# A transformer block on eight cores: one change in six places of the schedule

## The chip, the cores and the metric

The kernel runs on 8 cores of one Trainium2 chip as one program. Each core has a TensorE (matrix products; PE in the trace), VectorE (DVE), ScalarE (ACT), GpSimd (POOL) and SyncE (SP, here only a queue of transfers), an on-chip memory (SBUF) and accumulators of eight banks (PSUM). The metric is the device time in microseconds of the slowest core.

## The reference

One block on a sequence of 2048 rows of 1024, in float32: a hybrid mixer, attention to 256 memory rows, and a gated feed-forward with a causal convolution, each behind a norm and followed by a normed residual sum. The parts that the change touches:

```python
def rmsnorm(x, g):
    return (_rms(x) * g.astype(jnp.float32)).astype(x.dtype)
def spatial_gating(u, v, g_v, w_s, b_s):
    v = rmsnorm(v, g_v)
    vc = v.reshape(bsz, seq // SG_CHUNK, SG_CHUNK, SG_GROUPS, SG_GROUP_DIM)
    w = jnp.where(mask[None], w_s, 0.0).astype(v.dtype)
    mixed = jnp.einsum('gij,bnjgc->bnigc', w, vc) + jnp.transpose(b_s)[None, None, :, :, None].astype(v.dtype)
    return u * mixed.reshape(bsz, seq, c)
# mixer: attention | linear recurrence | gating, each normed by itself
    mixed = jnp.concatenate([_rms(a_out), _rms(b_out), _rms(c_out)], axis=-1) * mix_norm.astype(jnp.float32)
    return mixed.astype(h.dtype) @ w_out
def conv_gated_ffn(h, w_up, conv_w, conv_b, w_down):
    z = causal_dwconv(h @ w_up, conv_w, conv_b)
    g, up = jnp.split(z, 2, axis=-1)
    return (jax.nn.gelu(g) * up) @ w_down          # D_FF = 2816
# the block, three times: x = x + rmsnorm(y, norm_post)
```

## The kernel before, in words

Each core owns 256 of the 2048 rows, and works channels by rows: a tile is 128 channels by up to 258 rows (256 and two of the row before, for the convolution). Every float32 product is three products of rounded parts (`products`, L165 to L169): high by high (L167), and the two of high by low. So each weight must be split after its transfer. The class `Weights` does that by units of 128x1024 (128x1408 for `w_down`): `load` on SyncE into one of a few raw buffers (L131; with three buffers, unit u waits until unit u-3 is split), `hi` on ScalarE (the rounded high part, L140), and the remainder `lo` on VectorE (L147) or `one` on VectorE or GpSimd (L154). The high and low parts lie in three slots; a cast into a slot waits until TensorE has used what was in it. Every engine has one instruction stream in an order written out by hand; semaphores release it.

The stages, in order. **Own projections** (`own_projections`, to about 94 us): the core's queries, keys, gating and recurrence inputs. The gating values `sv` are three tiles of 128 rows by 256 channels; their norm's factor `rt` (one per row) and the gain `gB`, spread over all partitions by a transfer, are multiplied onto them on VectorE (L683). A mixing matrix `wT` has a corner filled with zeros behind that (L685), TensorE does the gating product (L752), and VectorE evicts it with its bias added and multiplies by `su` (L692, L694). Beside this, `key(m)`, `value(t)` and resident weights `R_` are made.

**Attention** (`attention`, to about 505 us): the sequence is gone through in eight chunks of 256 rows (`it` 0 to 7), each in eight or nine slots, one per head `s`. In a slot, TensorE computes the scores, ScalarE a sigmoid of them (`leave`, L1142), VectorE a running product (`stick`, L1235), GpSimd the differences (`take`, L1052), TensorE turns them (L1377) and applies them to the values (L1394). Between these lie parts of other work: the norm and the projections of the next chunk (`N`, an instance of `ChunkNorm`, scaled in two halves by VectorE and GpSimd, L330; `h` casts L1129), and the recurrence (taps of its convolution L1283, gates L1092 to L1097, scans, the sum `usum` L1294). In the last chunk there is no next chunk to project, and the memory's keys are made instead: `W.hi` and `W.lo` of `w_kv` units, then the product `m`. In each slot of it `W.hi(act, s + 2)` stood behind the gates and ahead of the head's casts, and `W.lo(dve, s + 2)` ahead of the head's chain on VectorE. On SyncE the load of `own_head` (L1008), which waits for the last tap (`tapped`), stood ahead of the loads of units 6 to 9.

**After attention** (`after_attention`): the memory's values (`values(1)` to `values(3)`), the recurrence's carried state (a transfer of `input_d`), the mixer norm `NM` in two segments (attention, recurrence; the gating part comes normed) with `Normed` `H` (squares L190, average L200, reciprocal L213, scaling L234, cast L257); then `w_out`, a residual join `J1`, the queries, memory attention, `w_o`, the join `J2`, the up product (44 units, in each three of 24 products), convolution taps and gate, and `w_down` (8 output tiles, two units each). In a `Join`, TensorE averages squares, ScalarE takes the root (L1486), VectorE joins the sum tile by tile (L1490, L1492), ScalarE casts it (`J2.cast`, L1530), VectorE takes the remainder (L1496). TensorE starts the first three units as the tiles come (`first_three`), tile k of the join for all of them. One `Weights` object `W` with three raw buffers runs through all of `w_kv`, `w_out`, `w_q`, `w_o`, `w_up` and `w_down`, so the first `w_up` units are cast in the output loop of `w_o`, by this line, in which `BACK` is the first unit of `w_o`:

```python
for n in range(KD):
    W.hi(act, BACK + n + 3)
```

In the feed-forward GpSimd takes the remainders of the up product's units from 4 on; the last two, and all of `w_down`'s, VectorE. Each `w_down` tile is evicted and scaled by VectorE (L1974); at the end, with the last norm's reciprocal (L1976), each of five tiles is multiplied and added to the residual by VectorE (L1979, L1981), and three by GpSimd (L1996, L1998), and stored (L1642).

## Time and profile before

| | us |
|---|---|
| three runs | 881.05, 881.19, 888.2 (median 881.19) |
| the profiled execution | 881.18 |
| its span on core 6, the slowest | 879.56 |
| spans of cores 0 to 7 | 876.6, 869.5, 872.4, 872.3, 874.6, 872.4, 879.6, 875.3 |
| TensorE busy on core 6 | 782.8 |

All views are of core 6. A row of a timeline gives the start, the duration, the engine, the line, the operation with its output and inputs, and in brackets the idle time before it and what ended it. A row "x3" is three like instructions in a row; its duration runs from the first one's start to the last one's end. SyncE's rows are its queue: a row lasts from the issue until the last of its issues is through.

### The profile page before, as it was taken

What the parts mean: (1) busy time and instruction counts of PE and PEld (TensorE: products, weight loads), DVE (VectorE), ACT (ScalarE), POOL (GpSimd) and SP (SyncE); (2) the same over time, 40 slices, a digit from 0 to 9 for tenths busy, and PEclk for the clock granted to TensorE, in tenths of its full rate; (3) what the DMA queues carried; (4) which work ended last, traced back from release to release, by engine and by line L of the source; (5) the groups of instructions that cost most, each with busy time, mean ns of one, the idle gap of its engine ahead of it and who ended that gap; (6) DMA issues with size and microseconds to landing.
All of it is one profiled execution on the core that took longest, in us unless ns stands there. A gap on an engine that the chain in (4) does not pass through costs nothing. (4 is left out here: it accounts for less than half of the span.)

```text
span 879.6 us, 17933 instructions; the slowest of 8 cores (869.5 to 879.6 us)
## 1 busy us (share of the span) xinstructions
PE 782.8 (89%) x5678; PEld 734.4 (84%) x5678; DVE 586.8 (67%) x964; ACT 486.8 (55%) x898; POOL 331.8 (38%) x392
## 2 busy tenths in 40 slices
PE   4979799999999999999787788799888999997993
PEld 4979698989889898989677678798877999997993
DVE  5658467778788778887875656666567555656443
ACT  6664364757567575758475445454446566654330
POOL 0176252636354453626432100010205888880002
PEclk9998999999999999999798899999999999999997
DMA  8773201011100101012104254322332655564531
GB/s 237 230 172 69 73 1 49 1 38 37 25 26 1 49 2 49 2 49 73 49 25 121 73 192 146 126 91 73 114 118 86 191 178 186 185 196 155 177 97 48
DMA packets 33433, 83.79 MB, mean 95 GB/s; under 512 B 3504, under 2 KB 17072, under 8 KB 33344
## 3 DMA queue, kind: packets, MB, share of 16 engines
q1 hardware_dynamic: 32256, 81.60, 30.5%
q0 software_dynamic: 1088, 1.06, 0.6%
q8 instruction: 49, 0.80, 0.4%
q14 instruction: 40, 0.33, 0.1%
HBM read 79.49 MB, written 2.11 MB: 93 GB/s over the span
## 5 line engine op out<-in xcount | busy, mean ns | idle before, releaser
L140 ACT ACTIVATE all_res_whi<-all_res_raw 128x1024 fp32r<-128x1024 f32 (+1 forms) x100 | 110.3, 1107 | 83.5 <-PE PS L169 52.7
L167 PE MATMUL PS<-blk_h_hi,all_res_whi 128*128 128x258 f32 x480 | 140.6, 293 | 16.7 <-DVE blk_h_lo L1496 9.5
L168 PE MATMUL PS<-blk_h_lo,all_res_whi 128*128 128x258 f32 x480 | 137.8, 287 | 0.0
L169 PE MATMUL PS<-blk_h_hi,all_res_wlo 128*128 128x258 f32 x480 | 137.7, 287 | 0.0
L1235 DVE TENSOR_TENSOR_SCAN sb_stick<-sb_leave,sb_start 128x514 f32<-128x514 f32 (+1 forms) x71 | 93.1, 1311 | 25.7 <-ACT sb_leave L1142 20.8
L167 PEld LDWEIGHTS PS<-blk_h_hi,all_res_whi 128*128 128x128 f32 x480 | 93.1, 194 | 19.9 <-issue 19.7
L154 POOL TENSOR_TENSOR all_res_wlo<-all_res_raw,all_res_whi 128x1024 fp32r<-128x1024 f32 x40 | 96.1, 2403 | 23.9 <-ACT all_res_whi L140 18.7
L1048 POOL COPY sb_left<-sb_stick 128x2 f32<-128x2 f32 (+1 forms) x71 | 17.6, 248 | 210.8 <-DVE sb_stick L1235 210.8
L168 PEld LDWEIGHTS PS<-blk_h_lo,all_res_whi 128*128 128x128 f32 x480 | 93.8, 195 | 0.2
L169 PEld LDWEIGHTS PS<-blk_h_hi,all_res_wlo 128*128 128x128 f32 x480 | 93.4, 195 | 0.0
L167 PE MATMUL PS<-all_h_h,all_res_kw_hi 128*128 128x256 f32 x256 | 74.7, 292 | 1.9 <-ACT sb_u L1094 1.2
L147 DVE TENSOR_TENSOR all_res_wlo<-all_res_raw,all_res_whi 128x1024 fp32r<-128x1024 f32 x44 | 56.2, 1283 | 29.7 <-ACT all_res_whi L140 29.6
L169 PE MATMUL PS<-all_h_h,all_res_kw_lo 128*128 128x256 f32 x256 | 72.4, 283 | 0.0
L168 PE MATMUL PS<-all_h_h,all_res_kw_hi 128*128 128x256 f32 x256 | 72.4, 283 | 0.0
L1052 POOL TENSOR_TENSOR sb_take<-sb_stick 128x512 f32<-128x512 f32 (+1 forms) x71 | 70.8, 997 | 0.4 <-POOL sb_left L1048 0.4
L167 PE MATMUL PS<-all_res_vw_hi,all_h_h 128*128 128x512 f32 x128 | 51.9, 405 | 5.5 <-PEq L91 2.8
L167 PE MATMUL PS<-tail_big_ah,all_res_whi 128*128 128x256 f32 x176 | 51.7, 294 | 5.5 <-DVE all_res_wlo L154 4.5
L168 PE MATMUL PS<-all_res_vw_lo,all_h_h 128*128 128x512 f32 x128 | 51.7, 404 | 0.0
L169 PE MATMUL PS<-all_res_vw_hi,all_h_h 128*128 128x512 f32 x128 | 51.6, 403 | 0.0
L167 PEld LDWEIGHTS PS<-all_h_h,all_res_kw_hi 128*128 128x128 f32 x256 | 48.9, 191 | 2.8 <-issue 2.5
L169 PE MATMUL PS<-tail_big_ah,all_res_wlo 128*128 128x256 f32 x176 | 50.4, 286 | 0.0
L168 PE MATMUL PS<-tail_big_al,all_res_whi 128*128 128x256 f32 x176 | 50.2, 285 | 0.0
(331 smaller groups left out, 2470.0 us busy)
## 6 DMA issues: line engine op xcount, KB each, us to landing
all_res_raw<-w_up SPq DMA_DIRECT2D x44, 512.0 KB, 4.4
all_res_raw<-w_down SPq DMA_DIRECT2D x16, 704.0 KB, 4.9
all_res_raw<-w_kv SPq DMA_DIRECT2D x16, 512.0 KB, 4.3
all_x_x<-xT SPq DMA_DIRECT2D x7, 1024.0 KB, 7.4
all_res_raw<-w_out SPq DMA_DIRECT2D x8, 512.0 KB, 3.9
all_res_raw<-w_q SPq DMA_DIRECT2D x8, 512.0 KB, 3.6
all_res_raw<-w_o SPq DMA_DIRECT2D x8, 512.0 KB, 3.4
own_w_raw<-w_own SPq DMA_DIRECT2D x6, 512.0 KB, 6.7
```

The source lines that it names most:

```text
L140: self.nc.scalar.activation(hi, self.raw[u % self.RAW][:, 0:n], ACT.Copy).then_inc(self.hi_ready, 1)
L147: (ops or self.nc.vector).tensor_tensor(lo, self.raw[u % self.RAW][:, 0:n], f32(hi), ALU.subtract).then_inc(self.ready, 1)
L154: ops.tensor_tensor(lo, self.raw[u % self.RAW][:, 0:n], f32(hi), ALU.subtract).then_inc(self.ready, 1)
L167: nc.tensor.matmul(out, wh, xh, start=start, stop=False)
L168: nc.tensor.matmul(out, wh, xl, start=False, stop=False)
L169: return nc.tensor.matmul(out, wl, xh, start=False, stop=stop)
L1048: nc.gpsimd.tensor_copy(left[0:n, slots[g][1], 0:q].unsqueeze(2), stick[0:n, g % 2, 0:q, 0:1])\
L1052: nc.gpsimd.tensor_tensor(take[0:n, g % 2, 0:q], stick[0:n, g % 2, 0:q, 1:], stick[0:n, g % 2, 0:q, 0:CH], ALU.subtract).then_inc(weighed, 1)
L1235: nc.vector.tensor_tensor_scan(flat(stick[:, g % 2]), flat(leave[:, g % 2]), flat(start), 1.0, ALU.mult, ALU.add)\
```

## The change

- *Gating.* VectorE's three scalings by factor and gain become three ScalarE copies scaled by the factor alone, between `key(1)` and `key(2)`; the gain becomes a column of the constants and a scalar operand of the eviction, whose bias stays. The transfer of `gB` is dropped, and the reciprocal moves ahead of `key(1)` on VectorE.
- *Last chunk of attention.* The casts and remainders of `w_kv` units move to the end of each slot's head work on their engines; the gates of its first slot move behind the `h` casts; VectorE's half of the last chunk's norm scaling moves ahead of the recurrence; `w_kv` units 6 to 9 load ahead of the own head.
- *Mixer norm.* Root, inverse, scaling and cast of the attention segment are done apart from those of the recurrence, between parts of the memory's values; all its scalings are VectorE's.
- *Feed-forward weights.* A second `Weights` object `F` takes `w_up` and `w_down`, with seven raw buffers: four in the space of the memory's keys and values, free behind memory attention, and the three of `W`. Its casts are up to eight units ahead at the start, and GpSimd takes the first two remainders of `w_down` too.
- *Last tiles.* The eight `w_down` tiles keep to their own half banks of PSUM; VectorE scales, normalises and adds five of them from there. ScalarE copies three (0, 2, 4) with their gain for GpSimd.

```diff
--- before.py
+++ after.py
...
+    def __init__(self, nc, S, raw, whi, wlo, tag="w", free=None):
...
+            elif free and self.first_free:
+                act.wait_ge(self.first_free[0], self.first_free[1] + free[0])
...
-    def on_pool(self, pool):
-        for k in range(self.ON_VECTOR, self.last):
-            self.scale(pool, self.nc.gpsimd, k, self.pool_scaled)
-    def on_vector(self, dve):
-        for k in range(KD + 2):
-            if k < self.ON_VECTOR:
+    def on_vector(self, dve, k0=0, k1=KD):
...
+                act.wait_ge(sv_inv, 1)
+                for t in range(VT):
+                    nc.scalar.activation(sv[:, t], sv[:, t], ACT.Copy, scale=rt[:, t:t + 1]).then_inc(sv_normed, 1)
...
-                key(1)
                 dve.wait_ge(sv_rooted, 1)
                 nc.vector.reciprocal(rt[:, :], rt[:, :]).then_inc(sv_inv, 1)
-                dve.wait_ge(sv_inv, 1)
-                dve.wait_ge(sg_in, 48)
-                for i in range(VT):
-                    nc.vector.scalar_tensor_tensor(out=sv[:, i], in0=sv[:, i], scalar=rt[:, i:i + 1], in1=gB[:, :],
-                                                   op0=ALU.mult, op1=ALU.mult).then_inc(sv_normed, 1)
+                key(1)
+                dve.wait_ge(sg_in, 32)
...
-                        nc.vector.tensor_tensor(mixed[rows, m], PS[rows, GATE_BANK[m][half], 0:T], bB[rows, m], ALU.add).then_inc(biased, 1)
+                        nc.vector.scalar_tensor_tensor(out=mixed[rows, m], in0=PS[rows, GATE_BANK[m][half], 0:T],
+                                                       scalar=column(C, "sg_norm", m)[rows], in1=bB[rows, m],
+                                                       op0=ALU.mult, op1=ALU.add).then_inc(biased, 1)
...
-                sp.wait_ge(tapped, (CONV - 1) * LT * NC)
-                sp.dma_start(own_head, A["own_head"]).then_inc(own_head_in, 16)
                 for n in range(6, KU + 6):
+                    if n == KU + 2:
+                        sp.wait_ge(tapped, (CONV - 1) * LT * NC)
+                        sp.dma_start(own_head, A["own_head"]).then_inc(own_head_in, 16)
                     W.load(sp, A["w_kv"][n])
...
-                    if s == 0:
+                    if s == 0 and it != NC - 1:
                         gates(g)
...
+                    if (it, s) == (NC - 1, 0):
+                        gates(g)
...
-                    if it == NC - 1:
-                        W.hi(act, s + 2)
...
+                    if it == NC - 1:
+                        W.hi(act, s + 2)
...
-                    if it == NC - 1:
-                        W.lo(dve, s + 2)
...
+                    if it == NC - 1:
+                        W.lo(dve, s + 2)
+                    if prep(g, 8) == NC:
+                        N.scale(dve, nc.vector, 0, NC - 2)
...
-                    if prep(g, 8) is not None:
+                    if prep(g, 8) not in (None, NC):
                         N.scale(dve, nc.vector, 0, prep(g, 8) - 2)
...
         n, w, v = KD * T, MT * T, LT * T + 4
+        turn_of = [(KD + 2 * VG + 3 * KD + i) % 3 for i in range(3)]
+        F = Weights(nc, S, [B["raw_ffn"][:, i] for i in range(4)] + W.raw, [W.whi[i] for i in turn_of], [W.wlo[i] for i in turn_of],
+                    tag="f", free=(W.used, ATTENDED))
...
-            return PS[:, 2 + n % 2, 0:OWN]
+            return PS[:, (2, 3, 5, 6)[n % 4], n // 4 * OWN:(n // 4 + 1) * OWN]
...
-                for name, units in (("w_out", KD), ("w_q", KD), ("w_o", KD), ("w_up", U), ("w_down", 2 * KD)):
-                    for u in range(units):
+                for name in ("w_out", "w_q", "w_o"):
+                    for u in range(KD):
                         W.load(sp, A[name][u])
+                sp.wait_ge(summed, XK * XH)
+                for u in range(U + 2 * KD):
+                    if u == 4:
+                        sp.wait_ge(W.ready, ATTENDED)
+                    F.load(sp, A["w_up"][u] if u < U else A["w_down"][u - U])
...
+                NM.root(act, slice(0, 1))
+                values(1)
+                W.hi(act, KU + 7)
                 for n in range(LT):
                     act.wait_ge(done, n + 1)
                     NM.square(mix[:, PAIRS + n], PAIRS + n)
-                values(1)
-                NM.root(act)
+                H.cast(act, 0, PAIRS)
                 W.hi(act, KU + 8)
+                NM.root(act, slice(1, 2))
                 values(2)
-                H.cast(act)
+                W.hi(act, OUT + 1)
+                H.cast(act, PAIRS, KD)
                 W.hi(act, OUT + 2)
                 values(3)
...
                 J2.root(act)
-                W.hi(act, UP + 3)
+                F.hi(act, 3)
                 J2.cast(act)
...
-                W.hi(act, UP + 5)
+                F.hi(act, 5)
                 J2.factor_root(act)
-                W.hi(act, UP + 6)
+                F.hi(act, 6)
                 table(ACT.Gelu_apprx_tanh)
+                F.hi(act, 8)
...
-                    W.hi(act, UP + u + 5)
+                    F.hi(act, min(u + 5, DOWN + 3))
...
-                    W.hi(act, DOWN + 2 * n + 4)
-                    act.wait_ge(W.used, DOWN + 2 * n + 2)
+                    F.hi(act, DOWN + 2 * n + 4)
+                    act.wait_ge(F.used, DOWN + 2 * n + 2)
                     nc.scalar.activation(sq[:, n, own], down_bank(n), ACT.Square).then_inc(squared, 1)
+                    if n in last_on_pool:
+                        act.wait_ge(J2.restored, n + 1)
+                        nc.scalar.activation(mix[:, n, own], down_bank(n), ACT.Copy, scale=column(C, "ffn_post", n)).then_inc(copied, 1)
...
-                W.lo(dve, KU + 5)
+                W.lo(dve, KU + 6)
+                NM.invert(dve, slice(0, 1))
...
+                W.lo(dve, KU + 7)
+                H.on_vector(dve, 0, PAIRS)
                 W.lo(dve, KU + 8)
+                NM.invert(dve, slice(1, 2))
                 values(2)
-                H.on_vector(dve)
+                W.lo(dve, OUT + 1)
+                H.on_vector(dve, PAIRS, KD)
                 W.lo(dve, OUT + 2)
                 values(3)
...
-                J2.on_vector(dve, W, UP + 3)
...
-                W.lo(dve, UP + 4)
+                F.lo(dve, 4)
...
-                    if u >= U - 2:
-                        W.one(dve, nc.vector, UP + u + 2)
...
-                        W.one(dve, nc.vector, DOWN + u)
-                    dve.wait_ge(J2.restored, n + 1)
-                    dve.wait_ge(squared, n + 1)
-                    nc.vector.tensor_scalar(mix[:, n, own], down_bank(n), column(C, "ffn_post", n), None, ALU.mult).then_inc(copied, 1)
+                        F.one(dve, nc.vector, DOWN + u)
                 dve.wait_ge(rooted, 1)
                 nc.vector.reciprocal(R[:, 0, own], R[:, 0, own]).then_inc(inverted_last, 1)
                 dve.wait_ge(inverted_last, 1)
                 for i, k in enumerate(last_of[0]):
-                    nc.vector.tensor_tensor(mix[:, k, own], mix[:, k, own], R[:, 0, own], ALU.mult).then_inc(shrunk, 1)
+                    nc.vector.scalar_tensor_tensor(out=down_bank(k), in0=down_bank(k), scalar=column(C, "ffn_post", k), in1=R[:, 0, own],
+                                                   op0=ALU.mult, op1=ALU.mult).then_inc(shrunk, 1)
                     dve.wait_ge(shrunk, i + 1)
-                    nc.vector.tensor_tensor(x[:, k, own], x[:, k, own], mix[:, k, own], ALU.add).then_inc(added, 1)
+                    nc.vector.tensor_tensor(x[:, k, own], down_bank(k), x[:, k, own], ALU.add).then_inc(added, 1)
...
-                H.on_pool(pool)
...
                 J2.on_pool(pool)
-                for u in range(UP + 4, DOWN):
-                    W.one(pool, nc.gpsimd, u)
+                for u in range(4, DOWN + 2):
+                    F.one(pool, nc.gpsimd, u)
...
-                def values(g):
+                def values(g, between=None):
                     if g >= 3:
                         pe.wait_ge(kv_lo, KU + MT * (g - 1))
-                    memory_value_products(nc, pe, W, [value_bank(g, t) for t in range(MT)], mem_hi, mem_lo)
-                values(1)
-                NM.average(pe)
+                    memory_value_products(nc, pe, W, [value_bank(g, t) for t in range(MT)], mem_hi, mem_lo, between)
+                values(1, lambda: NM.average(pe, slice(0, 1)))
...
+                NM.average(pe, slice(1, 2))
                 values(3)
...
+                first_three(J2, F, up_bank, lambda: J2.freed(pe, KD), PS[:, 7])
...
-                    else:
-                        pe.wait_ge(copied, n - 1)
+                    elif n >= 4:
+                        pe.wait_ge(squared, n - 3)
+                        pe.wait_ge(copied, len([k for k in last_on_pool if k <= n - 4]))
...
-                         ("vh", [P, MT, D], F32R, UV + 2 * KD * MEM))
+                         ("vh", [P, MT, D], F32R, UV + 2 * KD * MEM), ("raw_ffn", [P, 4, UNIT], F32, UV))
...
```

## Rows read from the trace of the kernel before

**Rows 1.** The page, busy time: engine, us, share, instructions.

```profile
PE 782.8 (89%) x5678; PEld 734.4 (84%) x5678; DVE 586.8 (67%) x964; ACT 486.8 (55%) x898; POOL 331.8 (38%) x392
```

**Rows 2.** TensorE's waits, core 6: line, releaser, total us, times, longest.

```profile
PE PS L167 <- DVE all_res_ktl L1247: 6.6, 2, 4.9
PE PS L752 <- DVE own_w_wT L685: 5.0, 1, 5.0
...
PE PS L167 <- DVE all_res_wlo L154: 4.5, 2, 3.6
PE PS L167 <- POOL all_res_wlo L154: 4.2, 2, 3.4
...
PE PS L167 <- DVE all_res_wlo L147: 2.8, 2, 2.5
...
PE PS L200 <- ACT blk_sq L190: 2.5, 1, 2.5
```

**Rows 3.** VectorE's timeline ahead of the gating: start, us, line, operation.

```profile
59.32 5.76 DVE L683 SCALAR_TENSOR_TENSOR own_w_sv<-own_w_sv,own_rt,own_w_gB 128x256 f32<-128x256 f32 x3 [0.17 <-DVE own_rt L679]
```

**Rows 4.** Windows behind the gating's wait: busy us by engine, granted clock, DMA.

```profile
65.70:71.20 5.50, 5.48 (x26) 5.50 (x27) 3.35 (x9) 4.57 (x7) 3.19 (x2) 0.50 0.17 44
71.20:75.50 4.30, 4.30 (x25) 4.30 (x25) 4.13 (x4) 0.42 (x1) 4.10 (x2) 0.62 0.00 0
```

**Rows 5.** ScalarE's timeline, end of the first stage.

```profile
86.36 3.30 ACT L581 ACTIVATE all_h_h<-all_x_x,columns 128x256 fp32r<-128x256 f32 x8
```

**Rows 6.** SyncE's queue in the last chunk: issues with their waits.

```profile
434.23 5.25 SPq L131 DMA_DIRECT2D all_res_raw<-w_kv  x3
...
463.47 28.37 SPq L131 DMA_DIRECT2D all_res_raw<-w_kv  x7
```

**Rows 7.** ScalarE's timeline, last chunk: idle before, releaser in brackets.

```profile
464.50 0.47 ACT L1092 ACTIVATE sb_r<-PS,columns 128x256 f32<-128x256 f32 x1 [6.14 <-DVE all_usum L1294]
...
468.49 1.06 ACT L140 ACTIVATE all_res_whi<-all_res_raw 128x1024 fp32r<-128x1024 f32 x1 [2.66 <-DMA all_res_raw<-w_kv]
```

**Rows 8.** Windows, last chunk: an undisturbed slot, a disturbed one.

```profile
446.70:451.00 4.30, 4.30 (x37) 4.26 (x37) 3.74 (x6) 4.24 (x7) 0.00 (x0) 1.00 0.00 0
...
464.70:478.00 13.30, 8.00 (x42) 7.40 (x41) 5.99 (x8) 6.13 (x15) 4.83 (x8) 0.74 0.70 198
```

**Rows 9.** VectorE's timeline, convolution's taps of the last chunk.

```profile
421.30 3.36 DVE L1283 SCALAR_TENSOR_TENSOR sb_xc<-att_xr,columns,sb_xc 128x256 f32<-128x256 f32 x3
```

**Rows 10.** GpSimd's timeline, the same stretch.

```profile
420.83 2.35 POOL L330 TENSOR_TENSOR all_x_x<-all_x_x,att_R 128x1024 f32<-128x1024 f32 x1
```

**Rows 11.** ScalarE's timeline, ahead of the join before the feed-forward.

```profile
651.16 1.05 ACT L140 ACTIVATE all_res_whi<-all_res_raw 128x1024 fp32r<-128x1024 f32 x1
652.50 0.51 ACT L1530 ACTIVATE blk_h_hi<-all_mix_mix,columns 128x258 fp32r<-128x258 f32 x1 [0.28 <-DVE all_mix_mix L1492]
```

**Rows 12.** VectorE's timeline inside that join.

```profile
655.72 0.48 DVE L1496 SCALAR_TENSOR_TENSOR blk_h_lo<-all_mix_mix,columns,blk_h_hi 128x258 fp32r<-128x258 f32 x1
656.12 1.22 DVE L147 TENSOR_TENSOR all_res_wlo<-all_res_raw,all_res_whi 128x1024 fp32r<-128x1024 f32 x1
```

**Rows 13.** TensorE's timeline, first products of the feed-forward.

```profile
653.81 0.36 PE L167 MATMUL PS<-blk_h_hi,all_res_whi 128*128 128x258 f32 x1 [3.12 <-DVE blk_h_lo L1496]
654.01 0.28 PE L168 MATMUL PS<-blk_h_lo,all_res_whi 128*128 128x258 f32 x1
654.13 0.28 PE L169 MATMUL PS<-blk_h_hi,all_res_wlo 128*128 128x258 f32 x1
```

**Rows 14.** The page, costliest groups: GpSimd's weight remainders in the feed-forward.

```profile
L154 POOL TENSOR_TENSOR all_res_wlo<-all_res_raw,all_res_whi 128x1024 fp32r<-128x1024 f32 x40 | 96.1, 2403 | 23.9 <-ACT all_res_whi L140 18.7
```

**Rows 15.** ScalarE's timeline, first cast of a `w_down` unit.

```profile
787.15 1.38 ACT L140 ACTIVATE all_res_whi<-all_res_raw 128x1408 fp32r<-128x1408 f32 x1 [2.83 <-DMA all_res_raw<-w_down]
```

**Rows 16.** VectorE's timeline in the last tiles.

```profile
872.79 0.94 DVE L1979 TENSOR_TENSOR all_mix_mix<-all_mix_mix,blk_R 128x256 f32<-128x256 f32 x1
...
874.70 0.43 DVE L1981 TENSOR_TENSOR blk_x<-blk_x,all_mix_mix 128x256 f32<-128x256 f32 x1
```

More of the change, by code:

```diff
@@ L120, in __init__ @@
         self.to, self.unit_at, self.cast, self.rest, self.taken = [], [], 0, 0, 0
+        self.first_free = free
     def load(self, sp, src, to=None):
@@ L235, in scale, with cast @@
             .then_inc(done, 1)
-    def on_pool(self, pool):
-        for k in range(self.ON_VECTOR, self.last):
-            self.scale(pool, self.nc.gpsimd, k, self.pool_scaled)
-    def on_vector(self, dve):
-        for k in range(KD + 2):
-            if k < self.ON_VECTOR:
+    def on_vector(self, dve, k0=0, k1=KD):
+        for k in range(k0, k1 + 2):
+            if k < min(k1, self.last):
                 self.scale(dve, self.nc.vector, k, self.scaled)
-            if k >= 2:
+            if k >= k0 + 2:
                 self.rest(dve, k - 2)
-    def cast(self, act):
-        for k in range(KD):
+    def cast(self, act, k0=0, k1=KD):
+        for k in range(k0, k1):
             if k >= self.last:
                 act.wait_ge(*self.given[1:])
-            elif k < self.ON_VECTOR:
+            else:
                 act.wait_ge(self.scaled, k + 1)
-            else:
-                act.wait_ge(self.pool_scaled, k + 1 - self.ON_VECTOR)
             self.nc.scalar.activation(self.hi[:, k], self.to[:, k, 0:self.n], ACT.Copy, scale=column(self.C, self.gain, k))\
@@ L812, in _, with memory_value_products @@
                 part(7)
-def memory_value_products(nc, pe, W, banks, hi, lo):
+def memory_value_products(nc, pe, W, banks, hi, lo, between=None):
     n = KD // 2
@@ L825, in memory_value_products @@
         last.then_inc(W.used, 1)
+        if half == 0 and between:
+            between()
 def attention(nc, PS, C, A, B, M, decay_d, input_d):
```

45 lines of the change are left out of this document (20 added, 25 removed).

## Prediction

> **What bounds the kernel now.** I first read busy time by engine: TensorE is busy 89% of the span, so an edit counts only where it fills TensorE's idle time or keeps its clock up [rows 1]. Next the waits of TensorE, by the instruction that ended them. Those that the change touches are the gating's 5.0 us, the memory keys' 6.6, the mixer norm's 2.5 and 2.5, and in the feed-forward 3.6 (VectorE) and 3.4 (GpSimd) [rows 2]. An idle stretch also costs afterwards: the windows behind the gating wait show a granted clock of 0.50, then 0.62, though TensorE is busy throughout [rows 4]. So I walked the timelines of the other engines back from each wait to the instruction that is late, and asked what is late next. The sum goes against the profiled execution: 879.56 us of span plus 1.62 outside it make 881.18, and the median is 881.19. All moments are those of the kernel before; core 6 is its slowest.
>
> **Gating scale at eviction: gains 7 (5 to 8.5).** Three VectorE scalings, 128x256, take 5.76 us, as GpSimd works beside them; TensorE waits for the small fill queued behind them [rows 2, 3]. They become three ScalarE copies. Eight copies of that shape took 3.30 us, 0.41 each [rows 5], so three take 1.25; with the reciprocal moved ahead of a key they end near 59.3, before TensorE is free at 60.7. They delay ScalarE's next square, and so GpSimd, by 0.65 us at most. The transfer of the gain's broadcast disappears; the gain becomes an operand of four evictions, which makes them 0.05 us longer (0.48 with one more operand against 0.43) [rows 12, 16]. Removed are the wait of 5.0 us and what half clock added, about 2.1 in the gating (5.5 us at 0.50) and 1.7 in the product behind it [rows 4]: 8.8 on TensorE. Next late is VectorE's end of the stage, behind the last value product, which comes 7.5 earlier. I take 7; 5 is the wait alone, 8.5 nearly all of it.
>
> **Last chunk: gains 9.5 (5 to 12).** SyncE issues three loads of `w_kv` from 434.23 and the next only from 463.47, as the load of the own head stands ahead of them in the queue and waits for the convolution [rows 6]. ScalarE therefore waits 2.66 us for the weights, casts at 468.49, and TensorE stands 4.9 us [rows 2, 7]. The slot from 464.7 takes 13.3 us, 8.0 of them TensorE work at a mean clock of 0.74; an undisturbed slot takes 4.3 [rows 8]. With four loads put ahead of the own head's wait the cast doesn't wait. But ScalarE at 464.50 had first waited 6.14 us for the recurrence's sum from VectorE [rows 7]. That wait stays, about 1 us shorter, because the remainders (1.2 us) now stand behind head work. The slot's product starts near 465.7 instead of 471.7: 6.0. In the slots behind it, each cast (1.05) moved behind the head work lets the head's chain start that much earlier, and the half clock behind the waits there goes in part: 3.5, together 9.5. ScalarE's own work in slots 1 to 8, about 42 of 51 us, is the floor that holds the gain under 12; the DMA wait of 2.66 and about as much half clock alone are the 5. What is delayed: the memory products wait for casts that now stand later in the same slot. TensorE reaches them at its end, so I cost this at nothing, and at 1 us a slot if that cover is gone (inside the 5).
>
> The last norm scaling moves ahead of the convolution's taps on VectorE. There it meets GpSimd's own half: the first tap began as GpSimd's 2.35 us began, and the three taps took 3.36, against 0.48 each for such an instruction elsewhere [rows 9, 10, 12]. The scaling's end, near 424.4 if blocked and 422.6 if not, is needed only when TensorE ends its projection at 428.9: nothing either way. The taps behind the scaling shift by 1.2 us, with the same cover.
> By the Trainium skill, "SBUF — State Buffer", section "Who interferes with whom", a VectorE instruction with two SBUF inputs and a GpSimd instruction that reads SBUF exclude each other for a whole instruction, which speaks against this place; [rows 9, 10] agree, and the sum is the same by either.
>
> **Mixer norm in two parts: gains 2.5 (1 to 4).** TensorE stood 2.5 us for the squares of the recurrent part, which wait for a transfer, and 2.5 for the first weight remainder behind the norm's chain [rows 2]. Now the attention half is averaged between the halves of a value product and the other after the next product, so both waits can go: 5. But VectorE has the same work to do before the output product, plus three scalings that were GpSimd's (0.43 each). Advancing its queue by hand gives the first output tile 5.4 us earlier and the second 3.3, since that one then waits for the last value remainder. Half clock behind this new wait would take 1.7 back. I take 2.5.
>
> **Join before the feed-forward: loses 4.2 (3.4 to 6).** The weight object for `w_out`, `w_q`, `w_o` now ends after 40 units. So the casts in the output loop for units beyond it, `W.hi(BACK+n+3)` at n=6 and 7, do nothing, and likewise the remainders. `F.hi(3)` casts three units, where one was left, ahead of the first `J2.cast`; that one started at 652.50 behind one cast of 1.05 [rows 11]. Two more make it 654.4. On VectorE `F.lo(3)` stands inside the join at k=3, where one remainder takes 1.22 us [rows 12]; three take 3.7, and TensorE's first product now needs the first two of them, where it needed none. It starts near 659.9 instead of 653.81 [rows 13], an idle of 9 us. The join's last split comes 1.9 + 2.4 = 4.3 later; TensorE, with a backlog, ends the three tiles at 669.4 instead of 666.0 at full clock: 3.4. If half clock lasts as long as behind the gating wait, 10 us [rows 4], the loss is 6; I take a third of that extra, 4.2, as the product waits for the join in any case. GpSimd and SyncE are not delayed: these first loads are issued 20 us ahead.
>
> **Feed-forward: gains 1.45 at its start (0 to 3), 0.8 in the middle, 7.1 at its end (3.5 to 8).** At the start TensorE stood 3.4 us for GpSimd's remainder of unit 6, whose cast stood behind two bases on ScalarE [rows 2]. It now stands ahead, but unit 8's cast, ahead of the loop too, waits for TensorE to end unit 5 with the bases queued behind it (1.1 us), and a gap of about 1.9 is left at unit 8. In the middle GpSimd's remainder, 2.40 us [rows 14], against 24 products at 0.12 us, 2.9 per unit [rows 13], is close behind TensorE, so seven buffers free only short waits for transfers. At the end ScalarE waited 2.83 us for `w_down` [rows 15], VectorE's remainder came late and TensorE stood 3.6 [rows 2]; half clock behind it cost 1.7, and two waits of 0.9 followed. With loads four units further ahead, and GpSimd doing the first two remainders (3.3 us each, an estimate by 2.40 times 1408/1024), all these go: 7.1. Other cores stood only 1.5 to 2.4 us there and gain 3.5 to 5.
>
> **Last tiles: gain 1.3 (0.5 to 2).** VectorE's instructions take 0.94 beside GpSimd's and 0.43 alone, and its five pairs end at 875.1 [rows 16]. Reading PSUM, a pair should take 0.48 + 0.43 and some 0.1 of issue all along, which ends them at 873.2; GpSimd's three tiles end near 873. The output stores follow the slower. Eight evictions go and three ScalarE copies come, both under the last products. If VectorE still met GpSimd, the gain would be 0.3.
> By the same section of the Trainium skill, a VectorE instruction with at most one SBUF input does not contend, and both new ones have one; [rows 16] show only the case with two.
>
> **The sum.** 7 + 9.5 + 2.5 − 4.2 + 1.45 + 0.8 + 7.1 + 1.3 = 25.5 on core 6, to 855.7 with what lies outside the span. Core 0, three us shorter before, gains 2 to 3.5 less at the feed-forward's end and comes to about 856.7. I predict 857.
>
> **Rivals.** (a) Less comes back: ScalarE, not the loads, binds the last chunk (5), the gating gains 5 and the join costs 6, which is 8.3 less: 865, up to 871 with the low ends elsewhere. For it speaks that ScalarE's wait of 6.14 us stays; against it, that it was idle for 9 of 51 us there. (b) More: all half clock in the last chunk goes (13), the gating gains 8.5, the norm 4 and the feed-forward's start 3: 881.2 − 33.5 = 848. For it: most windows of low clock lie behind waits that go. (c) It doesn't do what it says: the seven buffers fill no faster, as each unit still passes ScalarE's cast and one remainder in turn, so the feed-forward's end gains only 1.5 and its start nothing: 864. The 2.83 us wait was for a transfer, which speaks against it. (d) Slower: the 9 us idle in the join puts TensorE at half clock, and VectorE, short of time there, lets it idle again at each unit, so the clock stays down through the feed-forward. Each us of half clock costs 0.5; from 50 us of it the gain is gone, and over all 112 us of the up product it costs 56: 912. Against it: the longest low stretch in the trace is 10 us.
>
> **Chances.** My sum 0.6, (a) 0.15, (b) 0.12, (c) 0.10, (d) 0.03. The range, 845 to 871, holds all but (d) and the outer ends of (a) and (b). One per cent is 8.8 us, about what can be told from no change: faster is below 872.4 (0.88), the far end of (a) and (c) with several low ends together lies within it (0.09), slower 0.03.
>
> **What would show it.** No wait ahead of the gating, clock 1.00 from 61 to 75; four loads of `w_kv` ahead of the own head's and no cast in the last chunk ended by a transfer; two average groups in the mixer norm; three casts in a row between the last root and the join, three remainders inside it, and TensorE idle for 9 us there; a first `w_down` product with no wait; pairs of 0.48 and 0.43 at the end. The likeliest errors are the last chunk, whose slots I advanced, and the join, if the clock stays down longer than in the rows.

## The result, and the profile after

The changed kernel takes 854.93 us (median of five runs; before, measured beside it, 885.53). The ratio of the two is 0.9706, with a 95% interval of 0.9651 to 0.9761. One of the five runs (896.32) and one further down (901.42) had the cores of a die at a lower clock and count in no ratio. The profiled execution took 854.9 us; its spans lie between 852.0 and 853.4, so the cores now end within 1.4 us of each other, where they differed by 10. 857 was predicted, and the slowest core's span fell by 26.2 (from 879.6 on core 6 to 853.4 on core 4) where 25.5 was forecast for core 6. But the terms did not all come out as forecast.

To compare terms, I read six moments in TensorE's timeline on every core: its first product in attention (on core 6 at 93.95 before, 86.13 after), the end of its work ahead of the last chunk's value projection (417.94, 411.82), the fold of the heads, the first product of the queries, the first of `w_o`, and its last. Core 6 is shown, as before.

| stretch | forecast | core 6 | median of 8 cores |
|---|---|---|---|
| to attention's start (gating) | 7 | 7.8 | 7.1 |
| attention, to the last chunk | 0 | −1.7 | −1.5 |
| last chunk, to the fold | 9.5 | 13.7 | 10.7 |
| values of the memory and `w_out` (mixer norm) | 2.5 | 0.7 | 0.8 |
| `w_o` to TensorE's end (join −4.2, feed-forward 9.4) | 5.2 | 5.7 | 2.7 |
| behind TensorE's end (last tiles) | 1.3 | 0.8 | 1.0 |
| whole span | 25.5 | 27.5 | 20.8 |

The stretch from the queries to `w_o` is left out (0.4 on core 6). The 5.7 on core 6 are made of 1.4 in `w_o` itself, where a stretch of half clock went, −5.6 from there to the up product's unit 3, which is the first behind the join, and 10.0 from unit 3 to TensorE's end. In the medians the last two are −5.1 and 7.3.

The page, busy time, is that of core 4, now the slowest. On core 6 TensorE is busy for 773.7 us, 9.1 less than in [rows 1], as fewer products ran at half clock (mean granted clock 0.961 before, 0.968 after):

```profile
PE 774.7 (91%) x5678; PEld 727.6 (85%) x5678; DVE 571.4 (67%) x952; ACT 489.3 (57%) x904; POOL 336.6 (39%) x393
```

TensorE's waits on core 6 (line, releaser, total, times, longest). Of [rows 2] the gating's wait is gone, the memory keys' has shrunk from 6.6 to 0.6, and one of 9.6 us is new:

```profile
PE PS L171 <- DVE all_res_wlo L150: 13.9, 5, 9.6
...
PE PS L171 <- DVE all_x_vl L1811: 1.9, 1, 1.9
...
PE PS L171 <- POOL all_res_wlo L158: 1.8, 1, 1.8
...
PE PS L171 <- DVE all_res_ktl L1246: 0.6, 1, 0.6
```

**Gating.** ScalarE's timeline, and the windows from TensorE's gating on. The three copies take 1.31 us and end at 58.9; TensorE runs on at a granted clock of 1.00, where [rows 4] had 0.50 and 0.62:

```profile
57.62 1.31 ACT L563 ACTIVATE own_w_sv<-own_w_sv,own_rt 128x256 f32<-128x256 f32 x3
```

```profile
60.00:64.00 4.00, 4.00 (x37) 4.00 (x36) 2.17 (x6) 3.49 (x7) 4.00 (x3) 1.00 0.48 141
64.00:68.00 4.00, 4.00 (x32) 3.90 (x31) 3.83 (x4) 1.35 (x3) 3.86 (x4) 1.00 0.34 121
```

**Last chunk.** SyncE's queue and ScalarE. The own head's load now follows the `w_kv` loads up to unit 9; ScalarE still waits 5.21 us for the recurrence's sum (6.14 before [rows 7]), and its cast starts without a wait:

```profile
428.84 32.07 SPq L132 DMA_DIRECT2D all_res_raw<-w_kv  x7
461.00 0.38 SPq L1008 DMA_DIRECT2D att_xr<-own_head  x1
```

```profile
456.08 0.47 ACT L1091 ACTIVATE sb_r<-PS,columns 128x256 f32<-128x256 f32 x1 [5.21 <-DVE all_usum L1297]
...
458.04 1.07 ACT L143 ACTIVATE all_res_whi<-all_res_raw 128x1024 fp32r<-128x1024 f32 x1
```

VectorE's and GpSimd's halves of the norm scaling meet: GpSimd's runs from 414.71 to 417.08, VectorE's, which takes 1.23 us alone, lasts until 418.18:

```profile
415.18 3.00 DVE L326 TENSOR_TENSOR all_x_x<-all_x_x,att_R 128x1024 f32<-128x1024 f32 x1
418.09 1.66 DVE L1286 SCALAR_TENSOR_TENSOR sb_xc<-att_xr,columns,sb_xc 128x256 f32<-128x256 f32 x3
```

```profile
414.71 2.37 POOL L326 TENSOR_TENSOR all_x_x<-all_x_x,att_R 128x1024 f32<-128x1024 f32 x1
```

**Join.** ScalarE, VectorE and TensorE. Three casts stand ahead of the first `J2.cast`, three remainders inside the join, and TensorE is idle for 9.58 us; [rows 11 to 13] had one, one and 3.12:

```profile
628.90 2.94 ACT L143 ACTIVATE all_res_whi<-all_res_raw_ffn 128x1024 fp32r<-128x1024 f32 x3
631.74 0.50 ACT L1533 ACTIVATE blk_h_hi<-all_mix_mix,columns 128x258 fp32r<-128x258 f32 x1
```

```profile
635.30 3.49 DVE L150 TENSOR_TENSOR all_res_wlo<-all_res_raw_ffn,all_res_whi 128x1024 fp32r<-128x1024 f32 x3
```

```profile
638.01 0.55 PE L171 MATMUL PS<-blk_h_hi,all_res_whi 128*128 128x258 f32 x1 [9.58 <-DVE all_res_wlo L150]
```

**Feed-forward.** GpSimd's remainder of unit 8 waits 3.83 us for its cast, which leaves TensorE the 1.8 us above. At the end ScalarE's first `w_down` cast waits for TensorE's slot, no longer for a transfer [rows 15], and TensorE goes over to `w_down` without a pause:

```profile
665.44 2.36 POOL L158 TENSOR_TENSOR all_res_wlo<-all_res_raw_ffn,all_res_whi 128x1024 fp32r<-128x1024 f32 x1 [3.83 <-ACT all_res_whi L143]
```

```profile
766.13 1.38 ACT L143 ACTIVATE all_res_whi<-all_res_raw_ffn 128x1408 fp32r<-128x1408 f32 x1 [0.79 <-PE PS L173]
```

```profile
771.49 0.29 PE L173 MATMUL PS<-blk_h_hi,all_res_wlo 128*128 128x258 f32 x1
771.61 0.28 PE L171 MATMUL PS<-tail_big_ah,all_res_whi 128*128 128x256 f32 x1
```

**Last tiles.** VectorE's pairs take 0.48 and 0.42 while GpSimd works beside them, where [rows 16] had 0.94:

```profile
842.48 0.48 DVE L1997 SCALAR_TENSOR_TENSOR PS<-PS,columns,blk_R 128x256 f32<-128x256 f32 x1
843.07 0.42 DVE L2000 TENSOR_TENSOR blk_x<-PS,blk_x 128x256 f32<-128x256 f32 x1
```

### The profile page after: what moved, and what is told of

The parts are those of the page before. It is cut to its first block and busy times, and to the rows that moved or that the text cites. A ratio compares the mean times of both kernels' runs of the same rounds, so it can differ in the third digit from the quotient of the medians.

```text
span 853.4 us, 17911 instructions; the slowest of 8 cores (852.0 to 853.4 us)
## 1 busy us (share of the span) xinstructions
PE 774.7 (91%) x5678; PEld 727.6 (85%) x5678; DVE 571.4 (67%) x952; ACT 489.3 (57%) x904; POOL 336.6 (39%) x393
## 5 line engine op out<-in xcount | busy, mean ns | idle before, releaser
L1047 POOL COPY sb_left<-sb_stick 128x2 f32<-128x2 f32 (+1 forms) x71 | 13.1, 184 | 206.9 <-DVE sb_stick L1236 206.9
L143 ACT ACTIVATE all_res_whi<-all_res_raw 128x1024 fp32r<-128x1024 f32 (+1 forms) x64 | 69.4, 1086 | 30.2 <-PE PS L173 29.7
L158 POOL TENSOR_TENSOR all_res_wlo<-all_res_raw_ffn,all_res_whi 128x1024 fp32r<-128x1024 f32 (+1 forms) x24 | 59.3, 2472 | 13.4 <-ACT all_res_whi L143 12.4
L143 ACT ACTIVATE all_res_whi<-all_res_raw_ffn 128x1024 fp32r<-128x1024 f32 (+1 forms) x36 | 41.1, 1148 | 36.7 <-PE PS L173 36.7
L150 DVE TENSOR_TENSOR all_res_wlo<-all_res_raw,all_res_whi 128x1024 fp32r<-128x1024 f32 x40 | 49.0, 1228 | 19.3 <-ACT all_res_whi L143 19.0
L1520 POOL TENSOR_TENSOR blk_sq<-blk_sq 128x258 f32<-128x258 f32 x8 | 4.9, 643 | 121.3 <-DVE blk_h_lo L1499 121.3
L1380 PE MATMUL PS<-ident,sb_take 128*128 128x128 f32 (+1 forms) x270 | 41.1, 272 | 10.8 <-POOL sb_take L1051 10.8
```

Source lines behind the costliest of these rows:

```text
L143: self.nc.scalar.activation(hi, self.raw[u % self.RAW][:, 0:n], ACT.Copy).then_inc(self.hi_ready, 1)
L150: (ops or self.nc.vector).tensor_tensor(lo, self.raw[u % self.RAW][:, 0:n], f32(hi), ALU.subtract).then_inc(self.ready, 1)
L158: ops.tensor_tensor(lo, self.raw[u % self.RAW][:, 0:n], f32(hi), ALU.subtract).then_inc(self.ready, 1)
L1047: nc.gpsimd.tensor_copy(left[0:n, slots[g][1], 0:q].unsqueeze(2), stick[0:n, g % 2, 0:q, 0:1])\
L1380: last = nc.tensor.transpose(bank[:, k, r * P:r * P + n], take[0:n, g % 2, r, k * P:(k + 1) * P], C["ident"][0:n, 0:n])
L1520: self.nc.gpsimd.tensor_tensor(self.sq[:, k], self.sq[:, k], self.sq[:, k + 1], ALU.add).then_inc(self.paired, 1)
```

## The experiments

Three sets ran, each on a chip of its own, and these granted TensorE different clocks. On the chip of the result and in the first set no core shows a window at 0.81; in the second set a core spends 12 to 92 us at it, in the third 72 to 137 (the last section has rows). So times are compared within a set, and between sets only by stretches of the timeline that ran at like clocks. In the first set the runs of one kernel lie up to 12 us apart, more than most of its differences, so these too are read from stretches of the profiled runs. Where no other kernel is named, the changed kernel's stretches are those of the result's profiled run.

**The join's casts back in the output loop** (first set).

```diff
                 for n in range(KD):
                     W.hi(act, BACK + n + 3)
+                    F.hi(act, n - 5)
...
                     W.lo(dve, BACK + n + 3)
+                    F.lo(dve, n - 5)
```

> The changed kernel, with the first two `w_up` units cast and split in the output loop of `w_o` again (units 0 and 1 of `F`, at n=6 and 7). Theory, the join's term: TensorE's 9.6 us wait ahead of the first `w_up` product falls to about 3.1 and the low clock behind it shortens, so some 6 us come back: 849 (848 to 851) against 854.9. Rival, the idle is only moved: ScalarE and GpSimd reach units 4 to 8 no earlier, the wait at unit 8 grows from 1.8 to 5 or more, and the time stays above 853.

Its four runs took 851.79 (the profiled one), 852.4, 860.88 and 860.89 us, so the totals don't tell it from the changed kernel. TensorE's waits in it (core 2): the 9.6 us are gone, and 3.1 is the longest left at the remainders.

```profile
PE PS L171 <- DVE blk_h_lo L1499: 7.7, 4, 3.1
...
PE PS L171 <- DVE all_res_wlo L150: 5.1, 4, 3.1
```

Counted from the end of `w_o`, the first `w_up` product starts 6.5 us sooner than in the changed kernel on every core, the first of unit 3 4.6 sooner (median; 4.2 to 5.6), and the first `w_down` product 3.1 sooner (2.7 to 4.0). So the join's own price is 4.6 us: of the 6.5, the changed kernel's backlog makes up 1.9 in the three tiles of the join. The other 1.5 fall behind unit 8. Both kernels wait 1.77 us there (core 2), and behind that wait this kernel's clock is at half for 3.4 us, the changed kernel's at 1.00. Why was not settled. The two windows (this kernel's first; the granted clock stands third from the end):

```profile
665.90:669.30 3.40, 3.40 (x19) 3.40 (x18) 0.82 (x2) 0.40 (x1) 3.20 (x2) 0.50 0.60 161
```

```profile
667.90:671.30 3.40, 3.39 (x28) 3.40 (x29) 1.68 (x5) 1.29 (x3) 3.19 (x2) 1.00 0.51 154
```

The theory is confirmed in kind, at half the size that I had expected after reading the trace. The rival's mechanism fell, as the wait at unit 8 did not grow; its bound of 853 decides nothing, with two runs on either side.

**The mixer norm in one part** (first set): the orders of before on ScalarE, VectorE and TensorE, and GpSimd's three scalings.

```diff
-                values(1, lambda: NM.average(pe, slice(0, 1)))
-                values(2)
-                NM.average(pe, slice(1, 2))
+                values(1)
+                NM.average(pe)
+                values(2)
                 values(3)
```

> The changed kernel with the mixer norm in one part as before, GpSimd's three scalings included. The prediction's term: 2.5 us slower, 857.4 (856 to 859). Rival, from the two traces, where the start of the queries' product moved no more against the start of the values' product than by 0 to 0.7: the wait at the second output tile and the low clock behind it had taken it all back, so the time is 854 to 855.6.

855.21 us in the profiled run (857.09 in the median of four). From the values' product to the queries' it took 0.3 us less than the changed kernel in the median of the cores (between 2.6 less and 2.5 more). TensorE waits 2.53 us at the first output tile again, and no longer 1.9 at the second: the first output product comes 1.9 us later than in the changed kernel, and 2.2 of it come back behind it (medians). The wait for the squares, 2.5 in [rows 2], is 0.2 here on core 6, so it is not the split that removed it. The spread of the cores goes with the clock: the changed kernel takes 54.1 us for this stretch on core 1, with 0.5 us of it at half clock, and 56.8 on core 0, with 8.0. The rival holds: this part is worth nothing that these runs can tell.

```profile
512.98 0.36 PE L171 MATMUL PS<-blk_h_hi,all_res_whi 128*128 128x258 f32 x1 [2.53 <-DVE all_res_wlo L150]
```

**The gating's scale on VectorE again** (first set).

```diff
-                act.wait_ge(sv_inv, 1)
-                for t in range(VT):
-                    nc.scalar.activation(sv[:, t], sv[:, t], ACT.Copy, scale=rt[:, t:t + 1]).then_inc(sv_normed, 1)
...
+                for i in range(VT):
+                    nc.vector.scalar_tensor_tensor(out=sv[:, i], in0=sv[:, i], scalar=rt[:, i:i + 1], in1=gB[:, :],
+                                                   op0=ALU.mult, op1=ALU.mult).then_inc(sv_normed, 1)
```

> The changed kernel with the gating's scale and gain on VectorE again. The prediction's term: 7 us slower, 862 (860 to 863.5), TensorE waiting 5 us ahead of the gating and at half clock for some 10 us behind it. Rival, part of it is given back in attention, where the trace of the changed kernel shows a low clock window (3.4 us) that before had not: 5 to 6 slower, 860 to 861.

861.54 us in the profiled run (869.71 and 873.82 in two others). Attention starts 6.6 us later (median), the last chunk 4.8 later, and the span ends 4.9 later: some 1.8 us come back in attention. That is the rival. TensorE's wait:

```profile
PE PS L748 <- DVE own_w_wT L681: 5.0, 1, 5.0
```

**The own head's load ahead again** (first set).

```diff
+                sp.wait_ge(tapped, (CONV - 1) * LT * NC)
+                sp.dma_start(own_head, A["own_head"]).then_inc(own_head_in, 16)
                 for n in range(6, KU + 6):
-                    if n == KU + 2:
-                        sp.wait_ge(tapped, (CONV - 1) * LT * NC)
-                        sp.dma_start(own_head, A["own_head"]).then_inc(own_head_in, 16)
                     W.load(sp, A["w_kv"][n])
```

> The changed kernel with SyncE's load of the own head ahead of `w_kv` units 6 to 9 again; the casts stay behind head work. Theory, the loads: the cast of the unit loaded behind the convolution's wait ends late again, TensorE waits some 5 us at that key product and runs at half clock behind it: 5 to 9 us slower, 860 to 864. Rival, the order of the casts carries the last chunk's gain, as ScalarE is its floor: under 2 us slower, below 857.

855.05 us in the profiled run (855.7 in the median of four); the last chunk takes 0.2 us more (median; from 1.6 less to 2.5 more). My theory fell. The loads resume at 454.79, not at 463.47 [rows 6]. Of these 8.7 us, 6.4 are the earlier start of the chunk (411.58, before 417.94); within the chunk they come only 2.3 sooner. The cast waits 0.83 us, but it now stands behind the head's casts, so no head work waits with it, and the chunk's time shows none of it:

```profile
428.61 7.86 SPq L132 DMA_DIRECT2D all_res_raw<-w_kv  x3
454.35 0.34 SPq L1006 DMA_DIRECT2D att_xr<-own_head  x1
454.79 23.75 SPq L132 DMA_DIRECT2D all_res_raw<-w_kv  x8
```

```profile
458.74 1.06 ACT L143 ACTIVATE all_res_whi<-all_res_raw 128x1024 fp32r<-128x1024 f32 x1 [0.83 <-DMA all_res_raw<-w_kv]
```

**The casts ahead again** (second set), with the gates of the first slot; and **the whole chunk undone** (second set), by this, the edit above and the scaling's old place.

```diff
-                    if s == 0 and it != NC - 1:
+                    if s == 0:
                         gates(g)
...
+                    if it == NC - 1:
+                        W.hi(act, s + 2)
                     p = part(g)
...
+                    if it == NC - 1:
+                        W.lo(dve, s + 2)
                     p = part(g)
```

> The changed kernel with the last chunk's casts and remainders of `w_kv` ahead of the head's work again, and the gates of its first slot ahead of the `h` casts; `w_kv` units 6 to 9 still load ahead of the own head. Theory, the order of the casts carries the last chunk's gain, since the order of the loads alone turned out to be worth nothing: 6 to 11 us slower, 861 to 866. Rival, either of the two is enough, as early loads also let the casts run early: under 3 us slower, below 858.

> The changed kernel with all of the last chunk's edits undone (casts, gates, loads, place of the norm scaling). The prediction's term: 9.5 us slower, 864.4. By the two traces (median of the cores 10.9, core 6 13.7 from the last chunk's start to the fold): 865 to 869. Rival, a part of it is given back behind the chunk, since the mixer norm's first part waits for a transfer that doesn't depend on it: 861 to 863.

Their medians of four runs are 867.8 and 870.92 us. The last chunk takes 8.6 us more than in the changed kernel with the casts and remainders ahead (median; 6.3 to 9.4 by core), and 11.7 more with all undone (9.2 to 13.1). Beside the kernels with four raw buffers and with the last tiles evicted, which ran in the same set and keep the chunk as changed, it is 7.2 to 7.6 and 10.4 to 10.6. So the order of casts, remainders and gates carries the chunk. Loads and scaling together, which were not undone apart here, are worth another 3.2 (1.9 to 3.7) while the casts stand ahead; with the casts behind, the loads gave 0.2 above. TensorE's waits with the casts ahead show where: at the first slot 5.2 (3.1 in the changed kernel), and at the additions 3.0 again.

```profile
PE PS L171 <- DVE sb_vs L1253: 5.2, 1, 5.2
...
PE PS L1395 <- DVE all_h_acc L1271: 3.0, 2, 2.8
```

Both kernels then take 2.5 to 2.8 us less than the changed kernel from the values to the queries, the second rival's place. That is the clock again: five cores of the changed kernel have 8 us of half clock there, most cores of these two about 1 or less. Beside the two kernels of the same set the difference is between 0.0 and 1.4 us in the medians. So the rival is not borne out.

**Only the casts ahead** (third set): `W.hi` moved as above, `W.lo` left behind the head.

> The changed kernel with only ScalarE's casts of the last chunk ahead of the head's work again; VectorE's remainders stay behind it. Theory, ScalarE is the chunk's floor and the place of the casts carries it: 5 to 8 of the 8 us that casts and remainders together cost from the chunk's start to the fold. Rival, the remainders (1.2 us each, ahead of the running product that GpSimd and TensorE wait for) carry it: 3 or less for the casts alone.

870.3 us (median of four). The chunk takes 4.3 us more (3.3 to 5.9) than in the changed kernel beside it. Neither expectation holds: ScalarE's casts are about half of the 7.2 to 8.6. That the remainders and the first slot's gates are the other half follows by difference, from two chips, and was not run.

**Four raw buffers instead of seven** (second set) and **the first two `w_down` remainders on VectorE** (third set).

```diff
-        F = Weights(nc, S, [B["raw_ffn"][:, i] for i in range(4)] + W.raw, ...
+        F = Weights(nc, S, [B["raw_ffn"][:, i] for i in range(4)], ...
```

```diff
+                    if u >= U - 2:
+                        F.one(dve, nc.vector, u + 2)
...
-                for u in range(4, DOWN + 2):
+                for u in range(4, DOWN):
                     F.one(pool, nc.gpsimd, u)
```

> The changed kernel with four raw buffers for the feed-forward's weights (those in the space of the memory's keys and values) instead of seven. Theory, depth matters only where transfers run late: 0.8 us of the prediction's middle and at most half of the end's 7 come from buffers five to seven, the rest from GpSimd's remainders and the separate cast order: 855.5 to 859. Rival, the end's 7 us is the buffers' alone: 861 to 863, with ScalarE's first `w_down` cast waiting for its transfer again.

> The changed kernel with the first two remainders of `w_down` on VectorE again. The seven buffers gave about 1 us, so the feed-forward's end (7 us on core 6, 3.5 to 5 on others) must come from elsewhere. Theory: from these remainders, which stood behind VectorE's evictions and taps, so 2 to 4 us slower than the changed kernel beside it. Rival: from the transfers that four buffers and the early casts bring forward, so under 1 us slower.

With four buffers (858.65 us) TensorE has no wait at `w_down` on any core, and ScalarE's first `w_down` cast still waits for TensorE and not for its transfer:

```profile
769.62 1.38 ACT L143 ACTIVATE all_res_whi<-all_res_raw_ffn 128x1408 fp32r<-128x1408 f32 x1 [0.79 <-PE PS L173]
```

From the first `w_up` product to TensorE's end this kernel takes 1.2 us more than the changed kernel (median), which ran on another chip; beside the kernel with the last tiles evicted, of the same set and with seven buffers, it takes 0.4 less. So buffers five to seven gave nothing that these runs can tell. The rival fell, and of the theory the 0.8 us for the middle is not borne out.

With the remainders on VectorE (865.0 us, 863.73 for the changed kernel beside it) TensorE waits 0.9 to 1.6 us for them at `w_down` on every core, which it doesn't in the changed kernel (core 6):

```profile
778.04 0.39 PE L171 MATMUL PS<-tail_big_ah,all_res_whi 128*128 128x256 f32 x1 [1.05 <-DVE all_res_wlo L158]
```

From the up product's unit 40 to `w_down` it takes 1.2 us more (1.1 to 1.8 by core), but from the first `w_up` product to TensorE's end only 0.3 (median, from 1.5 less to 1.6 more). So GpSimd's two remainders are worth about 1 us, which is the rival's bound and not the theory's 2 to 4. Whether the rest of the end's gain comes from the fourth buffer, the casts' order or the evictions that went was not tried.

**The last tiles evicted again** (second set).

```diff
-                    nc.vector.scalar_tensor_tensor(out=down_bank(k), in0=down_bank(k), scalar=column(C, "ffn_post", k), in1=R[:, 0, own],
-                                                   op0=ALU.mult, op1=ALU.mult).then_inc(shrunk, 1)
+                    nc.vector.tensor_tensor(mix[:, k, own], mix[:, k, own], R[:, 0, own], ALU.mult).then_inc(shrunk, 1)
```

> The changed kernel with the last tiles evicted by VectorE again, GpSimd's being 2, 4 and 7. The prediction's term: 1.3 us slower, 856.2. By the traces of core 6, where the time behind TensorE's end fell from 14.0 to 13.1: 0.8 slower, 855.7. Rival, SyncE's eight stores and their landing set the end and the tiles none of it: no difference, 854.9.

860.84 us (median of four). Behind TensorE's end it takes 1.0 us more than the changed kernel, and 1.2 more than the two other kernels of its set that keep the last tiles as changed (medians): the term holds.

**The changed kernel again, and a better one** (third set). The second has the join's two lines from above, and casts one unit earlier in the feed-forward's loop:

```diff
-                    F.hi(act, min(u + 5, DOWN + 3))
+                    F.hi(act, min(u + (6 if u >= 2 else 5), DOWN + 3))
```

> The changed kernel itself, on the chip of the three kernels beside it, for comparison with them: 854.9 as before, if this chip's cores run alike; up to 858 if one of its dies shows a clock nearer 0.955 than 0.967, as in the second set of runs.

> The changed kernel with the first two `w_up` units cast and split in the output loop, as in join_early, and in the feed-forward's loop the cast one unit earlier from the third pass on (u + 6 for u + 5). Theory: the join gives 3.3 and the wait of 1.8 us at unit 8 goes as well, since TensorE has ended unit 5 some 4 us before its cast begins: 5 us under the changed kernel beside it, about 850. Rival, the earlier casts hold the bases behind them on ScalarE, TensorE waits for taps instead: no better than join_early, 3 under.

863.73 us (median of five) for the changed kernel on this chip and 858.54 for the better one, 5.2 less; against the kernel before beside them the ratios are 0.9718 (0.9695 to 0.9742) and 0.9659 (0.9631 to 0.9687). The better kernel's waits have no row in which TensorE waits for GpSimd's remainder, so the wait at unit 8 has gone too. It beats both kernels. The two edits were not run apart on this chip.

## Why the prediction was right or wrong

**Gating: right.** The wait, the low clock behind it and the new end of the copies (59.3 forecast, 58.9 on core 6) came as stated, and 7.8 and 7.1 lie beside 7. **What the sum lacked** is a term for attention: 1.7 us return there when the gating is faster. In the changed kernel low clock covers 87.3 to 90.7 and 101.0 to 104.4 on core 6; before, it covered 94.9 to 98.3 only. The second stretch is most of the 1.7: in the changed kernel and the first set's three that keep its gating, the cores with one such stretch of 3.4 us take 324.3 to 324.5 us for attention up to the last chunk, those with two 325.6 to 325.9; core 6 took 324.0 before. Why the second comes on some cores was not settled.

**Last chunk: the step that failed is the cause, "with four loads put ahead of the own head's wait the cast doesn't wait", and the price that followed from it.** The cast did not wait, but undoing the loads costs 0.2 us. I priced the wait that [rows 6, 7] show by itself; once the cast stands behind the head's casts, such a wait (0.83 us in that run) holds no head work. The order of casts, remainders and gates, priced at 3.5, is worth 7.2 to 8.6. In size, 10.7 in the median is within the bound of 12, and 13.7 on core 6 is above it: the half clock in this stretch fell from 23.8 us to 6.8 (rival (b) had all of it go). The bound was misread, too. "About 42 of 51 us" counts only the waits of 6.14 and 2.66 as ScalarE's idle time; from 441.6 to 492.9 it was busy for 35.1 of 51.3.

The scaling's new place cost nothing, as argued. It ended when GpSimd's half did plus 1.1 us, at 418.18, 6.2 before the forecast 424.4 in a chunk that starts 6.1 sooner. That it is needed only at the end of TensorE's projection is not shown: ScalarE's casts of the scaled tiles begin at 418.32, 3.5 us ahead of that end. What the new place gives by itself was not run.
By the Trainium skill, "SBUF — State Buffer", section "Who interferes with whom", a VectorE instruction with two SBUF inputs and a GpSimd instruction that reads SBUF contend for a shared port pair; whichever issues first holds it for its whole instruction, and the other blocks. The trace agrees: VectorE's ends 1.10 us behind GpSimd's, and took 1.23 alone.

**Mixer norm: the term of 2.5 was wrong, its range too.** The step that failed is that both waits of 2.5 go by the split, for a gain of 5. The wait for the squares is 0.2 without the split as well. The other wait, 2.53, is exchanged for 2.9 (0.6 + 0.4 + 1.9), of which the 1.9 at the second tile, for the last value remainder, was forecast. Undone, the part is worth 0.3 us or less.

**Join: right in mechanism; the whole is smaller than its range.** The casts, the remainders and the idle (9 us forecast, 9.58) came as stated. At unit 3 the loss is 4.6 us by the kernel with the casts back (4.2 forecast), and 5.1 in the median of the cores against the kernel before. The three tiles ran at half clock until 643.7 and took 11.4 us where I had 9.5 at full clock, so a part of the extra that I took from [rows 4] was lost. Further down 1.5 came back at unit 8, which leaves 3.1, under the range of 3.4 to 6.

**Feed-forward: right within a us in sum, its cause in part open.** From unit 3 to TensorE's end core 6 gains 10.0 us (9.35 forecast), the median core 7.3. The wait at unit 8 is 1.8 us (1.9 forecast), and TensorE passes to `w_down` without a pause. Buffers five to seven did not do this, and GpSimd's two remainders are about 1 us of it; the rest is open.

**Last tiles: right.** 1.3 forecast, 0.8 on core 6, 1.0 in the median.

The total was nearer than its terms, and that is luck: on core 6 the chunk gave 4.2 more, attention and the norm 3.5 less. The median core fell by 20.8, and the slowest is core 4, not core 0 as forecast. Rival (d) did not occur: behind the 9.58 us of idle the clock was back at 1.00 by 643.7, 6 us after TensorE resumed, and the up product ran at 1.00.

## What to carry to other kernels

A wait costs what stands behind it: before a long wait is booked as a gain, ask what else waits with it in that engine's queue, and whether the same change takes that away. Where a stream of weights is split into a second object, the old object's look-ahead stops at its last unit, and the first units of the new one land on the path between the stages unless they are issued in the old loop. Work that stands ahead of the critical chain in an engine's queue costs in every pass of the chain: here a cast of 1.05 us and a remainder of 1.2 in each slot came to 7.2 to 8.6 us in one chunk.

## What the runs showed of the hardware

In the middle of the up product, where TensorE is busy throughout in both, the chip of the result granted 1.00 and that of the third set 0.81 to the same kernel (core 2, windows of 20 us; the page's columns, the granted clock third from the end):

```profile
680.00:700.00 20.00, 20.00 (x170) 20.00 (x169) 11.77 (x29) 12.22 (x21) 17.18 (x8) 1.00 0.62 198
720.00:740.00 20.00, 20.00 (x170) 20.00 (x169) 11.78 (x28) 12.33 (x20) 16.70 (x8) 1.00 0.55 184
```

```profile
680.00:700.00 20.00, 20.00 (x160) 20.00 (x159) 11.28 (x27) 12.20 (x22) 16.25 (x8) 0.90 0.52 180
720.00:740.00 20.00, 20.00 (x153) 20.00 (x152) 10.93 (x26) 11.36 (x20) 15.00 (x7) 0.81 0.50 162
```

From the first `w_up` product to the first of `w_down` the second takes 6.2 us more in the median of the cores, more than most parts of this change are worth, and the kernel is the same in both.
The Trainium skill, "TensorE: Matmul & The Clock Gate", section "Seeing it yourself", tells of a current limiter that takes the clock to 13/16, which is 0.81. The rows of the third set agree, and the second set shows such windows too; on the chip of the result no core has one.
